# A decoder block in two phases: the mixer of all tiles, then the FFN of all tiles

**Profile.** The page is one execution under the profiler, slowest core; times in us unless marked ns, Lnnn a source line. Parts: engine busy times, 40 slices in busy tenths (PEclk is TensorE's granted clock), DMA queues, the critical chain, the costliest instruction groups (busy, mean ns, idle before and its releaser), DMA issues.

```text
span 1624.9 us, 27071 instructions; the slowest of 8 cores (1608.6 to 1624.9 us)
## 1 busy us (share of the span) xinstructions
PE 1331.5 (82%) x8674; PEld 855.0 (53%) x8818; DVE 767.3 (47%) x1993; ACT 595.6 (37%) x1315; POOL 326.2 (20%) x319
## 2 busy tenths in 40 slices
PE   0543345989898989898989898989899898999896
PEld 0211023647565656565656565656566565656564
DVE  0443344445555454554546364645454545464531
ACT  1544323334342524242525242434343342424231
POOL 0000001322222122221222122222122222122221
PEclk9999987999999999999999999999999999999998
DMA  8478823994342424242524233343433342433243
GB/s 205 181 201 196 225 51 79 207 188 145 104 146 94 156 92 169 78 169 78 182 74 150 102 121 127 104 156 104 156 103 138 107 140 99 157 100 135 91 157 117
DMA packets 88491, 218.79 MB, mean 135 GB/s; under 512 B 5768, under 2 KB 5920, under 8 KB 84384
## 3 DMA queue, kind: packets, MB, share of 16 engines
q1 hardware_dynamic: 82704, 194.87, 35.0%
q0 software_dynamic: 5648, 22.19, 8.7%
HBM read 214.05 MB, written 25.17 MB: 147 GB/s over the span
## 4 chain that ended last, share of the span: by engine, by line
PE 54%; DVE 23%; DMA 11%; issue 6%; ACT 3%; POOL 1%; DVEq 1%; SPq 1%; ACTq 0%; POOLq 0%
PE ps L635 18%; PE ps L616 15%; PE ps L548 7%; DMA fc2buf<-fc2s 5%; DMA xb<-wada 5%; DVE pt L426 4%; PE ps L407 4%; PE ps L450 3%; PE ps L465 3%; DVE xb L673 3%; DVE tmpS L509 2%; DVE sm L187 2%; DVE xb L253 1%; DVE tmp L661 1%; DVE vg L661 1%
## 5 line engine op out<-in xcount | busy, mean ns | idle before, releaser
L616 PE MATMUL ps<-hP,fc_sb 128*128 128x256 bf16 x4096 | 510.4, 281 | 7.2 <-ACT rl L620 4.4
L635 PE MATMUL ps<-fc2buf,hid 128*128 128x512 bf16 x1936 | 474.7, 385 | 29.3 <-DMA fc2buf<-fc2s 13.8
L616 PEld LDWEIGHTS ps<-hP,fc_sb 128*128 128x128 bf16 x4096 | 410.2, 101 | 103.1 <-issue 11.7
L622 POOL TENSOR_TENSOR hid<-rl 128x512 bf16<-128x512 f32 x256 | 272.7, 1067 | 936.2 <-ACT rl L620 872.4
L635 PEld LDWEIGHTS ps<-fc2buf,hid 128*128 128x128 bf16 x2048 | 201.5, 100 | 226.3 <-issue 42.0
L620 ACT ACTIVATE rl<-ps 128x512 f32<-128x512 f32 x256 | 152.1, 595 | 421.1 <-PE ps L616 413.6
L261 PE MATMUL ps<-rl,ones_sb 128*1 128x256 f32 x48 | 24.3, 609 | 114.7 <-DVE rl L257 112.7
L548 PE MATMUL ps<-w_out_sb,yT 128*128 128x512 bf16 x496 | 116.4, 383 | 2.3 <-DVE yT L534 1.4
L250 ACT ACTIVATE xb<-xb,sm 128x256 f32<-128x256 f32 x192 | 78.4, 493 | 106.8 <-DMA xb<-wada 106.8
L368 ACT ACTIVATE hP<-ps,mc 128x128 bf16<-128x128 bf16 x256 | 92.7, 467 | 29.8 <-PE ps L359 29.8
L377 DVE TENSOR_SCALAR hP<-ps,mc 128x128 bf16<-128x128 bf16 x256 | 67.5, 337 | 73.5 <-PE ps L359 73.5
(11 more groups left out here) (80 smaller groups left out, 1238.3 us busy)
## 6 DMA issues: line engine op xcount, KB each, us to landing
fc2buf<-fc2s SPq DMA_DIRECT2D x240, 512.0 KB, 3.8
xb<-wada SPq DMA_DIRECT2D x24, 1024.0 KB, 7.7
xb<-x SPq DMA_DIRECT2D x16, 1024.0 KB, 6.1
out<-xb SPq DMA_DIRECT2D x16, 1024.0 KB, 5.0
fc_sb<-w_fc POOLq DMA_DIRECT2D x4, 2048.0 KB, 19.9
fc2buf<-w_fc POOLq DMA_DIRECT2D x16, 512.0 KB, 7.8
fc2s<-fc2buf SPq DMA_DIRECT2D x16, 512.0 KB, 6.3
w_in_sb<-w_in POOLq DMA_DIRECT2D x2, 1536.0 KB, 23.4
```

Source lines behind the costliest of these rows:

```text
L616: ins = e.matmul(ps[:, fb, jj * T:(jj + 1) * T], lhsT=fc1_sb[:, k, j * 128:(j + 1) * 128], rhs=h2T[:, k, :], start=(k == 0), stop=(k == 7))
L622: sc.op(POOL, lambda e: e.tensor_tensor(out=hid[:, jp % 3, :], in0=rl[:, jp % 2, :], in1=rl[:, jp % 2, :], op=ALU.mult), reads=[buf("rl%d" ...
L635: ins = e.matmul(ps[:, 2 * s + hf, :], lhsT=hid[:, jp % 3, jj * T + s * 128:jj * T + (s + 1) * 128], rhs=fc2buf[:, sl, jj, hf * 512:(hf + ...
```

**Timings so far.**

| what | value |
|---|---|
| time, median (lowest to highest) | 1632.91 us (1631.17 to 1744.33) |
| span of the profiled execution, slowest core (all cores) | 1624.9 us (1608.6 to 1624.9) |
| TensorE busy | 1331.5 us, 82% |
| VectorE, ScalarE, GpSimd busy | 767.3, 595.6, 326.2 us |
| mean granted TensorE clock, die 0 and die 1 | 0.961, 0.958 |
| moved by DMA | 218.79 MB, 135 GB/s |
| chain that ended last | TensorE 54%, VectorE 23%, DMA 11% |

**Reference program.**

```python
mod = silu(c) @ w_ada + b_ada                      # w_ada: 1024 x 6144
h = rms_norm(x, norm1_pre) * (1 + scale1) + shift1
z = h @ w_in                                       # 1024 x 1536
u, v = split(gelu(z[..., :1024]))                  # 512 each
v = layer_norm(v); v = w_causal @ v per head and chunk of 128 rows, + b_spatial
y_a = u * v
y_b = (trailing mean over 2, 4, 8, 16 rows, one width per group of 128 columns, minus z_b)
y_b = (y_b @ w_pool[g] + b_pool) * pool_scale
x = x + gate1 * rms_norm(concat(y_a, y_b) @ w_out, norm1_post)
h = rms_norm(x, norm2_pre) * (1 + scale2) + shift2
f = square(relu(h @ w_fc1)) @ w_fc2                # 1024 x 4096, 4096 x 1024
x = x + gate2 * rms_norm(f, norm2_post)
```

**Modification.** The kernel runs in two phases. Phase one does the mixer of all 16 tiles and stores its result (`x1s`, 16.8 MB) to DRAM. Phase two reads it back and does the FFN of all tiles. The buffers of `w_in` and `w_out` take up parts of `w_fc2` at the end of phase one, so that all of `w_fc1` and `w_fc2` lies in SBUF as bf16 in phase two, and nothing is read back in slabs. The products of fc2 follow those of fc1 at a distance of three pairs, across tile borders.

The prologue computes only scale1 and shift1 before the first tile. The other four vectors are accumulated in pieces (one of VectorE's 128x1024 operations each), nine before the loop and three in each mixer tile. The weights `w_fc1` and `w_fc2` are cast in flight during phase one. Pooling is a product with a banded matrix on TensorE, with a 16-column tail for the chunk before, and `w_pool` is multiplied into the last third of `w_in` once. The rstd chains become two small GpSimd operations (a power of -0.5), the layer norm's sums a `bn_stats`, and the mixer takes its PSUM banks in turn from all eight.

```diff
+NXH = 7
+NHZ = 5
+LAG = 3
...
-        w_in_sb = _st.enter_context(nc.sbuf_tensor("w_in_sb", [128, 8, 1536], BF16))
-        fc2buf = _st.enter_context(nc.sbuf_tensor("fc2buf", [128, 3, 2, 1024], BF16))
...
+        w_in_sb = sb("w_in_sb", [128, 8, 1536], BF16)
+        w_out_sb = sb("w_out_sb", [128, 8, 1024], BF16)
+        fc1_sb = sb("fc1_sb", [128, 8, 4096], BF16)
+        fc2a_sb = sb("fc2a_sb", [128, 6, 2, 1024], BF16)
...
+        stage = fc1_sb[:].rearrange("p k n -> p (k n)").bitcast(F32).rearrange("p (q c) -> p q c", c=1024)
+        ring = fc2a_sb[:].rearrange("p q j n -> p (q j n)").bitcast(F32).rearrange("p (q c) -> p q c", c=1024)
+        winbT = fc2a_sb[:].rearrange("p q j n -> p (q j n)")[:, 0:4096].rearrange("p (g n) -> p g n", g=4)
+        wpool_sb = fc2a_sb[:].rearrange("p q j n -> p (q j n)")[:, 4096:4608]
+        fc2_in = w_in_sb[:].rearrange("p k n -> p (k n)").rearrange("p (q j n) -> p q j n", j=2, n=1024)
+        fc2_out = w_out_sb[:].rearrange("p k n -> p (k n)").rearrange("p (q j n) -> p q j n", j=2, n=1024)
...
+        def ada_load(c, k, ap, b, key):
+            sc.dma(SP, lambda e: e.dma_start(out=ap, in_=wada_d[c, k, :, :]), key, writes=[b])
+        def ada_acc(k, ap, b, acc, accb):
+            if k == 0:
+                sc.op(DVE, lambda e: e.tensor_scalar(out=acc, in0=acc, scalar1=scv[:, 0:1], scalar2=None, op0=ALU.mult),
+                      reads=[buf("s_sc")], writes=[accb])
+            else:
+                sc.op(DVE, lambda e: e.scalar_tensor_tensor(out=acc, in0=ap, scalar=scv[:, k:k + 1], in1=acc,
+                                                            op0=ALU.mult, op1=ALU.add),
+                      reads=[b, buf("s_sc")], writes=[accb])
...
+        for q in range(16):
+            ada_load(1 if q < 8 else 0, q % 8, stage[:, q, :], buf("stg%d" % q), "wa%d" % q)
...
+        def rstd(src, src_bufs, n, inv, c_out, tag):
+            t0 = c_out + n
+            sc.op(POOL, lambda e: e.tensor_scalar(out=sm[:, t0:t0 + n], in0=src, scalar1=inv, scalar2=EPS,
+                                                  op0=ALU.mult, op1=ALU.add),
+                  reads=src_bufs, writes=[buf(tag + "_v")])
+            sc.op(POOL, lambda e: e.tensor_tensor(out=sm[:, c_out:c_out + n], in0=sm[:, t0:t0 + n],
+                                                  in1=nhalf[:, 0:n], op=ALU.pow),
+                  reads=[buf(tag + "_v"), buf("nhalf")], writes=[buf(tag)])
...
+        def z_part(i):
+            hT = hT_sb[:, i % 2]
+            for s in range(2):
+                b, = banks(1)
+                def mm(e, s=s, b=b):
+                    ins = None
+                    for k in range(8):
+                        ins = e.matmul(ps[:, b, :], lhsT=hT[:, k, s * 128:(s + 1) * 128], rhs=w_in_sb[:, k, 1024:1536],
+                                       start=(k == 0), stop=(k == 7))
+                    return ins
+                sc.op(PE, mm, reads=[buf("hT%d_%d" % (i % 2, s)), buf("w_in_z")], writes=[bk(b)])
+                z = zslot(i, s)
+                sc.op(ACT, lambda e, b=b, z=z: e.activation(out=hz[:, z, :], in_=ps[:, b, :], func=AF.Identity),
+                      writes=[bk(b), buf("hz%d" % z)])
...
+                def mm(e, gp_=gp_, b=b):
+                    ins = None
+                    for gg in range(2):
+                        g = gp_ * 2 + gg
+                        gs = slice(g * 128, (g + 1) * 128)
+                        for s in range(2):
+                            c0 = gg * T + s * 128
+                            z = zslot(i, s)
+                            if i == 0 and s == 0:
+                                e.matmul(ps[:, b, c0:c0 + 128], lhsT=hz[:, z, gs], rhs=band[:, g, 144:272],
+                                         start=True, stop=False)
+                                ins = e.matmul(ps[:, b, c0:c0 + 16], lhsT=hz[:, z, gs], rhs=band[:, g, 272:288],
+                                               start=False, stop=True)
+                            else:
+                                zp = zslot(i, s - 1)
+                                e.matmul(ps[:, b, c0:c0 + 128], lhsT=hz[:, z, gs], rhs=band[:, g, 0:128],
+                                         start=True, stop=False)
+                                ins = e.matmul(ps[:, b, c0:c0 + 16], lhsT=hz[:, zp, gs], rhs=band[:, g, 128:144],
+                                               start=False, stop=True)
+                    return ins
+                zb = [buf("hz%d" % z) for z in ((2, 3, 4) if i else (zslot(0, 0), zslot(0, 1)))]
+                sc.op(PE, mm, reads=zb + [buf("band")], writes=[bk(b)])
+                def ev(e, gp_=gp_, b=b):
+                    ins = None
+                    for gg in range(2):
+                        g = gp_ * 2 + gg
+                        ins = e.activation(out=yT[:, 4 + g, :], in_=ps[:, b, gg * T:(gg + 1) * T], func=AF.Identity,
+                                           bias=mc[:, 32 + g:33 + g])
...
+        nrm(0)
+        nrm_h(0)
+        bs0 = tr_pe(0)
+        x_load(1, x_d, 0)
+        for q in range(16):
+            ada_acc(q % 8, stage[:, q, :], buf("stg%d" % q), stage[:, q // 8 * 8, :], buf("stg%d" % (q // 8 * 8)))
+            if q == 7:
+                ada_cols(stage[:, 0, :], buf("stg0"), G1, C_BA + 8, C_N1)
+        ada_cols(stage[:, 8, :], buf("stg8"), SH1, C_BA, None)
...
+        for c in (2, 4, 3, 5):
+            for k in range(8):
+                pieces.append((c, k))
+            if c in (2, 5):
+                pieces.append((c, 8))
...
+            def mm_f(e, k=k, b=b):
+                ins = None
+                for g in range(4):
+                    ins = e.matmul(ps[:, b, g * 128:(g + 1) * 128], lhsT=winbT[:, g, k * 128:(k + 1) * 128],
+                                   rhs=wpool_sb[:, g * 128:(g + 1) * 128], start=True, stop=True)
+                return ins
...
+        piece_loads(0)
+        z_part(0)
+        sp_part(0)
+        band_part(0)
+        x_load(2, x_d, 0)
+        fc1_v = fc1_d.rearrange("p (k n) -> p k n", k=8)
+        for k in range(8):
+            sc.dma(POOL, lambda e, k=k: e.dma_start(out=fc1_sb[:, k, :], in_=fc1_v[:, k, :]), "fc1_%d" % k,
+                   writes=[buf("fc1_%d" % k), buf("stg%d" % (2 * k)), buf("stg%d" % (2 * k + 1))])
+        for p in range(9):
+            piece_acc(p)
+            piece_loads(p + 1)
+        p_next = 9
...
+        def slab(q):
+            return fc2a_sb[:, q] if q < 6 else fc2_in[:, q - 6] if q < 12 else fc2_out[:, q - 12]
+        def slab_load(q):
+            extra = [RB[q]] if q < 6 else [buf("w_in_u"), buf("w_in_v"), buf("w_in_z")] if q < 12 else [buf("w_out")]
+            sc.dma(POOL, lambda e: e.dma_start(out=slab(q), in_=fc2_v[:, q]), "fc2_%d" % q,
+                   writes=[buf("fc2_%d" % q)] + extra)
...
+        def fc2(g):
+            j, jp = divmod(g, 16)
+            h = g % NHZ
+            sl = slab(jp)
+            for a in range(4):
+                s, hf = divmod(a, 2)
+                b = acc_banks[j][a]
+                def mm(e, s=s, hf=hf, b=b):
+                    ins = None
+                    for jj in range(2):
+                        ins = e.matmul(ps[:, b, :], lhsT=hz[:, h, jj * T + s * 128:jj * T + (s + 1) * 128],
+                                       rhs=sl[:, jj, hf * 512:(hf + 1) * 512],
+                                       start=(jp == 0 and jj == 0), stop=(jp == 15 and jj == 1))
+                    return ins
+                sc.op(PE, mm, reads=[buf("hz%d" % h), buf("fc2_%d" % jp)], writes=[bk(b)])
...
+        for n in range(NT):
+            if n == 10:
+                for q in range(6):
+                    slab_load(q)
+            if n + 1 < NT:
+                v_part(n + 1)
+            if n + 2 < NT:
+                nrm(n + 2)
+                nrm_h(n + 2)
+            elif n + 2 == NT:
+                nrm(NT)
+                nrm_h(NT)
+            if n == NT - 1:
+                fc1(0)
+                act1(0)
+                fc1(1)
+                act1(1)
+            for s in range(2):
+                bs = out_pe(n, s)
+                ts = [tmpslot(), tmpslot()]
+                gate_rows(bs, gp1, buf("gp1"), ts)
+                res_stats(s)
+                if s == 0:
+                    ts0 = ts
+                    if n + 1 < NT:
+                        vn_part(n + 1)
+            if n == NT - 1:
+                for q in range(12, 16):
+                    slab_load(q)
+            res_add(n, 0, ts0)
+            x_store(n, 0, x1_d, 1)
+            res_add(n, 1, ts)
+            x_store(n, 1, x1_d, 1)
+            if n + 3 < NT:
+                x_load(n + 3, x_d, 0)
+            elif n + 3 <= NT + 1:
+                x_load(n + 3, x1_d, 1)
+            if n + 2 < NT:
+                tr(n + 2, G1, SH1)
+            elif n + 2 == NT:
+                tr(NT, G2, SH2)
+            if n + 1 < NT:
+                z_part(n + 1)
+                for _ in range(3):
```

(229 more changed lines are left out.)

716 lines of the change are left out of this document (251 added, 465 removed).

**Forecast.** TensorE was taken to bound the kernel before in its steady part. Front 125, mixer 384, FFN 940 and tail 8 us summed to 1457 us; the forecast was 1460 us, range 1390 to 1550 us.

**Effect.** The edit saved 10.9% of the run time.

The changed kernel takes 1449.25 us (median of 4 runs, 1445.28 to 1462.63), the kernel before 1632.04 us (4 runs). The ratio is 0.891, with a 95% interval of 0.886 to 0.896: faster by 183 us. One run of the kernel before, 1744.33 us, was disturbed and is left out of the ratio. The profiled execution has a span of 1443.7 us.

A forecast was written before the change was run, and what follows sets the result against it.

The forecast's parts named there:

- the main reason: Whole kernel: what remains of the old time after the change is matmul work that nothing removes.
- The front: Prologue up to the first out projection: two of six modulation chunks load in 43 us, other loads behind; 125 us.
- A mixer tile of 24 us: Mixer phase: TensorE and VectorE near 20 us each per tile, in-order chain between; 16 x 24 = 384 us.
- The FFN at 56.6 us per tile, 906 us: FFN phase: 55.5 us of fc1 and fc2 pairs plus about 1.1 us of transposes per tile, 16 tiles, no pauses.
- The correction to 940 us: FFN phase: the 906 us raised to 940 us for a granted clock of 0.95 to 0.97.
- The strongest way to the other side: Mixer phase: TensorE half idle at clock 0.67, every tile 40 us, 1710 us in all; chance of slower 0.04.
- end: Tail of the kernel, put at 8 us in the sum.

**Why the prediction was right.**

The forecast was 1460 us; measured were 1449.25 us. The direction and the main reason, that nothing but waits and overheads can go and that the matmul work stays, held: an FFN tile takes 56.5 us where 56.6 were forecast. That the sum came out within 1% is luck: its errors, +26, -59, +18 and +2 us, cancel.

The main cause of the measured outcome is in two parts.

First, the repeated part: the time per tile, over 15 tiles, went from 85.4 to 78.4 us (21.9 for the mixer and 56.5 for the FFN), 104 us in all. In the kernel before, TensorE waited for VectorE in front of the pooling products, 42.6 us in 1000 us, and its matmuls just behind ran at half speed for a while (3.62 us instead of 1.91). With the pooling adds alone left out of the kernel before, and no phases, the time per tile fell to 79.2 us and the whole time by 91 us, from 1625.2 to 1533.8 us. So work taken off VectorE in front of the pooling products is enough for 6.2 of the 7.0 us per tile, without the two phases; 79.2 and 78.4 us are close. That the product with the banded matrix does in the changed kernel what leaving out the adds did there is argued from its trace: TensorE waits 22.5 us in all in the mixer loop, and none of it in front of that product. It was not run alone, and neither were the shorter rstd chains, `bn_stats` and the eight PSUM banks, so their shares are open.

Second, the front: TensorE's repeated part starts at 146.8 us instead of 271.3. With all modulation vectors put back in front of the mixer loop it started at 215.0 us, but its tiles took 19.7 instead of 21.9 us, and the time rose by 34 us net, to 1482.69 us. The other 56 us of the front come from the first tile's mixer: before it ran alone for 60 us behind the modulation, at a granted clock of 0.67 from 240 to 280 us; now all of it up to the pooling product is done by 75.6 us, under the loads. This is read from the timelines, in which the last product of the modulation starts at 204.7 us before and at 211.5 us with all vectors in front; no run moved the first mixer alone.

Against these stands a cost that the prediction did not have. At the handover from mixer to FFN the late loads of `w_fc2` wait for each other on GpSimd's queue, and TensorE waits 44.7 us behind them; with that order among the loads removed the kernel took 1402.45 us, 47 us less.

Point by point:

- **The front, put at 125 us up to the first out projection, with fc1's load taking its part of the queues.** It was 150.7 us. The size failed, not the mechanism: nine pieces of modulation weights share the DMA engines with fc1's 16.8 MB, and TensorE waited 67.6 us for the last of them. With fc1's load held back until they were in, that wait was 21.3 us.
- **A mixer tile of 24 us, from two engines near 20 us.** The tiles took 21.9 us on average. TensorE's 20 us were right; VectorE's were put too high: it was busy for 230 of the 325 us from 150 to 475 us, so 15.5 us per tile. TensorE waited 1.5 us per tile, where the forecast had 4 us on top of its work. The forecast also counted 16 such tiles from the first out projection on, but the products of the first one lie before it. The term was 384 us; from the first out projection to the first FFN product were 325 us.
- **The FFN at 56.6 us per tile, 906 us.** It was 56.5 us. The correction to 940 us, for a granted clock of 0.95 to 0.97, failed. It took that clock as a property of a busy TensorE, but the means held short half-speed stretches behind waits; in the FFN, without waits, the clock was 1.00 from 550 to 1400 us.
- **The handover was not in the sum at all.** The FFN part took 958 us from its first product to its last, 54 us over 16 tiles of 56.5 us: 44.7 us of gaps, 8.5 us for the last out projection, and about 1 us of slow products behind the gaps. The loads of the last ten fc2 slabs name the buffer of the whole region, so within a region each waits for the one before, on GpSimd's queue, with work that TensorE needs behind them. With that order removed the kernel took 1402.45 us. This could have been read from the diff.
- **The strongest way to the other side, mixer tiles of 40 us at a low clock.** It did not happen: from 200 to 250 us, one of the two lowest such stretches of the mixer loop, TensorE was still busy for 43.3 us of 50 at a clock of 0.90. The stretch that the 40 us were taken from was a single tile's chain with nothing beside it, while in the loop two tiles are in work at once and the products take all eight PSUM banks in turn. That this makes the difference is argued, not shown by a run.

The four errors are +26, -59, +18 and +2 us (front, mixer, FFN with handover, end), -13 in all.

**What to carry to other kernels.**

Before a kernel whose parts are woven together is split in phases, look at what TensorE waits for in it: waits of 3.6 us per tile on VectorE's pooling went together with a loss of 6.2 us, since the products behind them ran slower (3.62 us instead of 1.91), and taking that work off VectorE was enough for most of the steady gain. When a load takes over a buffer that others have read, let only the first one wait for them, with the others issued behind it on the same queue, and give each piece a name of its own, above all on a queue that also computes. A load moved later is not gone: holding back 16.8 MB shortened one gap of TensorE by 46 us and opened one of 27 us elsewhere.

**What the runs showed of the hardware.**

TensorE's clock follows its gaps at a small scale. In the kernel before, the granted clock was 0.62 from 1005 to 1012 us, behind two waits of 2.0 and 2.15 us with 0.38 us of matmuls between, and 1.00 from 1020 to 1085 us, a stretch with one wait of 1.92 us in it. The two levels fit the Trainium skill (page "TensorE: Matmul & The Clock Gate", section "What's actually happening"), which has a gated level of 1.2 GHz and a full one of 2.4 GHz: the fc1 product's 3.62 us is near twice its 1.91 us.

With all eight cores in dense matmuls each of them was granted 1.00 from 550 us to 1400 us. The same page of the Trainium skill (section "Seeing it yourself") warns that dense matmuls on three or more cores of a die are held at 13/16 of the clock. That would have made the FFN's 904 us about 1113 us, by estimate from the page; no run here shows it, and the measurement decides.

Loads through different queues slow each other: the median piece of `w_ada` in the changed kernel landed in 7.7 us, but beside fc1's loads one was waited for from 104 to 126 us, and with fc1 held back TensorE's wait for the nine pieces fell from 67.6 to 21.3 us. The Trainium skill (page "DMA: Bandwidth & Descriptors", section "Queues, rings and completion order") says that each DMA engine takes packets from its queues in turn. The traces fit this, in that rows of x loaded beside fc1 were late in both kernels (up to 46.2 us in the changed one, 32.1 us with fc1 held back, against medians of 4.6 and 6.0 us from 60 to 250 us), but they do not show the turns themselves.
